# Second layer: the 1024-column modulation section summed on VectorE and GpSimd during the projections

**Profiler page.** The page is one execution under the profiler, slowest core; times in us unless marked ns, Lnnn a source line. Parts: engine busy times, 40 slices in busy tenths (PEclk is TensorE's granted clock), DMA queues, the critical chain, the costliest instruction groups (busy, mean ns, idle before and its releaser), DMA issues.

```text
span 784.2 us, 11547 instructions
## 1 busy us (share of the span) xinstructions
PE 759.6 (97%) x4960; PEld 410.0 (52%) x4967; DVE 356.6 (45%) x560; ACT 160.4 (20%) x368; POOL 58.2 (7%) x70
## 2 busy tenths in 40 slices
PE   6999999999999999999899999999999999999987
PEld 5655646886434443444245546788643444344424
DVE  0206899786422232132248956788732223213222
ACT  3111224504112111120021111460411211112002
POOL 0410052001100000000010005200110000000000
PEclk8999999999999999999999999999999999999999
DMA  8999699898999999999999970679979999999993
GB/s 313 369 357 409 237 386 410 315 390 327 426 409 427 426 419 424 424 420 425 421 398 401 387 287 8 250 286 393 387 303 399 427 426 419 424 427 417 425 421 148
DMA packets 52980, 289.45 MB, mean 369 GB/s; under 512 B 3448, under 2 KB 5808, under 8 KB 27840
## 3 DMA queue, kind: packets, MB, share of 16 engines
q1 hardware_dynamic: 51200, 285.30, 90.4%
q0 software_dynamic: 1488, 3.31, 1.3%
q10 hardware_dynamic: 240, 0.08, 0.0%
HBM read 286.31 MB, written 2.37 MB: 368 GB/s over the span
## 4 chain that ended last, share of the span: by engine, by line
PE 77%; DMA 12%; DVE 5%; SPq 3%; issue 2%; ACT 1%; POOL 0%; DVEq 0%; ACTq 0%
PE ps L1236 23%; PE ps L879 12%; PE ps L1266 12%; PE ps L1150 7%; DMA ring<-in_w_e_up 5%; PE ps L1220 4%; DMA ring<-in_w_e_down 4%; DMA ring<-in_w_mod 3%; PE ps L897 3%; PE ps L1281 2%; SPq L635 1%; PE ps L727 1%; DVE pT L1860 1%; PE ps L1248 1%; PE ps L1028 1%
## 5 line engine op out<-in xcount | busy, mean ns | idle before, releaser
L1236 PE MATMUL ps<-ring,xe 128*64 128x512 f32 x688 | 151.6, 594 | 4.2 <-DMA ring<-in_w_e_up 4.2
L879 PE MATMUL ps<-ring,hT 128*128 128x512 f32 (+1 forms) x320 | 125.7, 551 | 0.0
L1236 PEld LDWEIGHTS ps<-ring,xe 128*64 128x64 f32 x688 | 48.6, 137 | 105.1 <-issue 100.6
L2205 DVE COPY ye<-ps 64x512 f32<-64x512 f32 (+1 forms) x28 | 19.3, 689 | 163.7 <-PE ps L1266 163.5
L1266 PE MATMUL ps<-ring,exhid 128*32 128x512 f32 x736 | 92.3, 594 | 0.8 <-DMA ring<-in_w_e_down 0.6
L879 PEld LDWEIGHTS ps<-ring,hT 128*128 128x128 f32 x320 | 60.1, 190 | 60.7 <-issue 58.4
L1150 PE MATMUL ps<-hT,ring 128*128 128x256 f32 x256 | 57.1, 381 | 0.0
L2189 DVE RECIPROCAL exhid<-exhid 128x512 f32<-128x512 f32 x16 | 53.6, 3353 | 0.5
L2187 DVE TENSOR_SCALAR exhid<-exhid 128x512 f32<-128x512 f32 x16 | 6.8, 427 | 103.2 <-ACT exhid L1678 103.2
L1266 PEld LDWEIGHTS ps<-ring,exhid 128*32 128x32 f32 x736 | 26.0, 110 | 53.0 <-issue 49.4
L1150 PEld LDWEIGHTS ps<-hT,ring 128*128 128x128 f32 x256 | 48.0, 190 | 7.4 <-issue 1.0
(11 more groups left out here) (294 smaller groups left out, 867.0 us busy)
## 6 DMA issues: line engine op xcount, KB each, us to landing
ring<-in_w_mod SPq DMA_DIRECT2D x24, 2048.0 KB, 16.8
ring<-in_w_e_up SPq DMA_DIRECT2D x23, 2048.0 KB, 19.9
ring<-in_w_e_gate SPq DMA_DIRECT2D x20, 2048.0 KB, 22.8
ring<-in_w_e_down SPq DMA_DIRECT2D x19, 2048.0 KB, 23.1
beside<-in_w_e_gate SPq DMA_DIRECT2D x8, 2048.0 KB, 22.1
ring<-in_w_in SPq DMA_DIRECT2D x7, 2048.0 KB, 20.4
beside<-in_w_e_down SPq DMA_DIRECT2D x7, 2048.0 KB, 20.3
beside<-in_w_e_up SPq DMA_DIRECT2D x5, 2048.0 KB, 18.6
```

The costliest lines, as they stand in the source:

```text
L879: mm = pe.matmul(bank[:, 0:width], hT[:, k, b * P:(b + 1) * P], w[:, k, :], start=(k == 0), stop=(k == KD - 1))
L1236: mm = pe.matmul(bank[PLACES * j:PLACES * j + PLACES, :], xe[:, k, c:c + PLACES], w[:, j, i, :], start=(k == 0), stop=(k == KD - 1))
L2205: ins = dve.tensor_copy(ye[r, plane, 512:1024], bank[r, :])
```

**Starting point.**

- median of 3 runs: 786.34 us (785.84 to 786.58)
- profiled execution, its own time: 786.11 us
- its span: 784.2 us
- mean granted TensorE clock: 0.995
- PE busy: 759.6 us (97%)
- DVE busy: 356.6 us (45%)
- ACT busy: 160.4 us (20%)
- POOL busy: 58.2 us (7%)
- HBM: 368 GB/s over the span

**Task.**

```python
def _modulation(cond, w_mod, b_mod):
    m = (jax.nn.silu(cond) @ w_mod + b_mod)[:, None, :]
    return jnp.split(m, 6, axis=-1)

for l in range(DEPTH):                       # DEPTH = 2, once with c_ctx, once with c
    sh1, sc1, gt1, sh2, sc2, gt2 = _modulation(c, w_mod[l], b_mod[l])
    h = _rmsnorm(x, g_mix[l]) * (1 + sc1) + sh1
    (aq, ak, av), (mq, mk, mv, ig, lf), og = _project(h, w_in[l], ...)   # 1024 x 2832
    att = _block_attention(aq, ak, av)
    h_ml, fin_f, fin_b = _mlstm_bidir(mq, mk, mv, ig, lf, ...)
    x = x + gt1 * _mixer_out(att, h_ml, og, g_mh[l], w_out[l])
    h = _rmsnorm(x, g_ffn[l]) * (1 + sc2) + sh2
    x = x + gt2 * _moe(h, w_router, b_router, w_e_gate[l], w_e_up[l], w_e_down[l])
```

**Modification.** In the second layer, section 2 is no longer multiplied by TensorE. For the context tokens VectorE sums the eight weighted rows into `placesum[0]`, after its last rows of section 1 and ahead of the copy of `scanT`. For the latent tokens ScalarE makes the eight weighted rows one by one, in `place_products`, between its copies of the aq banks, and GpSimd adds them into `placesum[1]`, at the head of its work for the layer. TensorE adds up the partitions of both sums in `place_sums`, between the two halves of the mo projection. The two places in the mixer where TensorE multiplied the section get two and four warm matmuls (512 columns, bfloat16 zeros). The slot of the section's first half is released by the sums. VectorE waits for TensorE's reading of the sums before it writes over them in the rotary part.

```diff
+        placesum = (work[:, 0:D], work[:, D:2 * D])
+        placeprod = tuple(a[:, :, :].rearrange("p b n -> p (b n)")[:, 0:D] for a in (qkr, og))
...
 # SyncE, was_read
+                    elif i < section_slots(ml, ms) - 1 and (ml, ms) == (DEPTH - 1, 2):
+                        sp.wait_ge(placed_v, KD // section_slots(ml, ms) * (i + 1))
+                        sp.wait_ge(placed_a, KD // section_slots(ml, ms) * (i + 1))
...
 # TensorE
+                def place_sums():
+                    bank = begin(("modrow", l, 2))
+                    pe.wait_ge(placed_v, KD)
+                    pe.wait_ge(placed_p, KD - 1)
+                    for b in range(NB):
+                        for g in range(4):
+                            mm = pe.matmul(bank[32 * g:32 * g + 32, 0:D // 4], lone[:, 31 - b:63 - b],
+                                           placesum[b][:, g * D // 4:(g + 1) * D // 4], start=(b == 0), stop=(b == NB - 1))
+                    done(("modrow", l, 2), mm)
...
-                project("mo")
+                if l + 1 < DEPTH:
+                    project("mo")
+                else:
+                    project("mo", (0,))
+                    place_sums()
+                    project("mo", (1,))
...
-                        at = (0, 2, 4, 5) if l == 0 else (0, 4)
-                        if n in at:
-                            section_rows(l, 2, at.index(n))
+                        if l == 0 and n in (0, 2, 4, 5):
+                            section_rows(l, 2, (0, 2, 4, 5).index(n))
+                        elif l > 0 and n == 0:
+                            warm((("ST", 0), l), 2)
+                        elif l > 0 and n == 4:
+                            warm(("p10", l), 4)
...
 # ScalarE
+                def place_products(*ks):
+                    for k in ks:
+                        slot, n, _ = weights["mod", l, 2, k // 4]
+                        act.wait_ge(slot_landed[slot], 16 * (n + 1))
+                        w = slot_space(slot).rearrange("p (k n) -> p k n", k=4)[:, k % 4, :]
+                        if k == 0:
+                            act.wait_ge(h_v, HV_STEPS * l + 8)
+                        if k > 2:
+                            act.wait_ge(placed_p, k - 2)
+                        act.activation(placeprod[k % 2] if k else placesum[1], w, ACT.Copy,
+                                       scale=cT[:, NB * k + 1:NB * k + 2]).then_inc(placed_a, 1)
+
+                if l + 1 == DEPTH:
+                    place_products(0, 1, 2)
                 for b in range(NB):
+                    if l + 1 == DEPTH and b == 1:
+                        place_products(3, 4)
                     key = (("aq", b), l)
                     bank = full(act, key)
                     act.activation(qk[:, b, 0:NQ * HD], bank[:, :], ACT.Copy).then_inc(free(key), 1)
+
+                if l + 1 == DEPTH:
+                    place_products(5, 6, 7)
...
 # VectorE
                 section_sums(l, 1, SUM_TURNS[l][1])
+                if l + 1 == DEPTH:
+                    dve.wait_ge(h_a, HA_STEPS * l + 8)
+                    dve.wait_ge(h_v, HV_STEPS * l + 8)
+                    for k in range(KD):
+                        slot, n, _ = weights["mod", l, 2, k // 4]
+                        dve.wait_ge(slot_landed[slot], 16 * (n + 1))
+                        w = slot_space(slot).rearrange("p (k n) -> p k n", k=4)[:, k % 4, :]
+                        if k == 0:
+                            ins = dve.tensor_scalar(placesum[0], w, cT[:, 0:1], None, ALU.mult)
+                        else:
+                            dve.wait_ge(placed_v, k)
+                            ins = dve.scalar_tensor_tensor(placesum[0], w, cT[:, NB * k:NB * k + 1], placesum[0], ALU.mult, ALU.add)
+                        ins.then_inc(placed_v, 1)
                 key = ("scanT", l)
...
+                if l + 1 == DEPTH:
+                    full(dve, ("modrow", l, 2))
                 turned = work[:, 0:QW].rearrange("p (h d) -> p h d", d=HD)
...
 # GpSimd, head of the layer
+                if l + 1 == DEPTH:
+                    for k in range(1, KD):
+                        pool.wait_ge(placed_a, k + 1)
+                        if k > 1:
+                            pool.wait_ge(placed_p, k - 1)
+                        pool.tensor_tensor(placesum[1], placesum[1], placeprod[k % 2], ALU.add).then_inc(placed_p, 1)
```

More of the change, by code:

```diff
@@ L433, in build @@
         sum_step, late_step = sem("sum_step"), sem("late_step")
+        placed_v, placed_a, placed_p = sem("placed_v"), sem("placed_a"), sem("placed_p")
         def full(eng, key):
```

**After the run.** The edit cost 2.3% of the run time.

The changed kernel takes 804.07 us (median of 4, 803.29 to 804.22) where the kernel before takes 786.09 us (785.83 to 786.58): the ratio is 1.0226, with a 95% interval of 1.0211 to 1.0241. It is 18 us slower. The span of the profiled execution went from 784.2 to 802.4 us, and the mean granted clock of TensorE from 0.995 to 0.979 (0.983 to 0.987 in the three other executions of the changed kernel, which were not clearly faster: 803.29, 803.94 and 804.22 us against 804.20 us).

What follows compares the result with a forecast made beforehand. The prediction took TensorE to bound the second layer's projections, with its delay reaching the end nearly whole. It summed 786.3 + 15.3 (turns) + 0.7 (clock) - 0.5 (removed work) = 801.8 us and predicted 801.5 us, range 789 to 805.

Steps and rivals of the forecast that it cites:

- TensorE bounds this stretch, and a delay there reaches the end: Second layer's projections: TensorE runs without a gap, so delaying it in the mixer reaches the end nearly whole.
- The removed multiplications bring about 0.5 us: Second layer's mixer: 3.7 us of matmuls removed, 2.2 us come back; of 1.5 us less, about 0.5 us counts.
- VectorE alone would already be about 1.4 us late: Ahead of the scan's copy: eight passes need 10.2 us against 8.52 us idle, making TensorE about 1.4 us late.
- The two engines take turns, 1.3 + 2.0 = 3.3 us a step, 15.3 us in all: Ahead of the scan's copy: VectorE's passes and GpSimd's additions alternate over seven steps; TensorE loses 15.3 us.
- A lower clock could add 0.7 us: Behind TensorE's pause at the scan's copy: a lower clock could add 0.7 us.
- The strongest way to "not slower": No collision, 1.2 us passes fitting the idle time, full 1.5 us gained: 784.8 us; chances faster 0.05, within 0.2% 0.10.

**Why the prediction was right in its direction and size, and where one term missed.**

**Main cause.** The change put VectorE's eight passes and GpSimd's seven additions into the same stretch, ahead of a copy for which TensorE waits. When VectorE reads two float32 tensors from SBUF and GpSimd does too, they exclude each other for most of an operation. Together a pass and an addition cost 3.28 us; alone they last 1.28 and 2.35 us, and follow each other every 1.37 and 2.50 us. VectorE needed 23.95 us (459.83 to 483.78) instead of 10.5 us, and TensorE stood idle for 15.66 us instead of 0.41: some 15 of the 18 us, the rest being mostly a lower clock behind the wait. With GpSimd's additions left out the passes took 1.37 us and the kernel 790.06 us instead of 804.07. With the additions kept where they were and VectorE's sum moved to PSUM it took 794.73 us. With the additions put behind the passes it took 793.31 us. These three show the cause from three sides.

The Trainium skill, "SBUF — State Buffer", section "SBUF: two separate sides", says that a VectorE operation with two SBUF inputs and a GpSimd operation that reads SBUF compete for one shared pair of ports, and that whichever starts first holds it for the whole instruction. The traces agree in kind: collision with both operands in SBUF, none with the sum in PSUM. In size they show a little less than full exclusion: 3.28 us for the pair, against 1.28 + 2.35 = 3.63 us for the two durations alone.

**TensorE bounds this stretch, and a delay there reaches the end.** Right. Counted from the layer's first projection, the row maxima came 15.24 us later, the expert stage 19.36 us and the end of the span 18.8 us; the layer itself had begun 0.61 us earlier, so that the span is 18.2 us longer. The weight stream did not run ahead meanwhile: it fell to 1 GB/s.

**The removed multiplications bring about 0.5 us.** Right. The mixer behind the projections became 1.43 us shorter and the partition sums cost 1.00 us, which leaves 0.43 us. With VectorE's passes left out, the rest of the change took 785.42 us against 786.59, a gain of about 1 us.

**VectorE alone would already be about 1.4 us late.** Nearly right. Without GpSimd's additions TensorE's idle time rose from 0.41 to 2.17 us, by 1.8 us.

**The two engines take turns, 1.3 + 2.0 = 3.3 us a step, 15.3 us in all.** The turns are what happened; that the sum fits so well (15.24 us) is luck, for its errors cancel. An addition takes 2.35 us and not 2.0, since scaling GpSimd's 640-column operation of 1.24 us by its columns was the wrong model, and its 1024-column masking operation of 2.33 us the right one. Against that, a turn is shorter than the sum of its two durations. And VectorE's first multiplication, counted with 0.8 us, waited too and took 2.84 us, while the last of the seven passes, counted with 3.3 us, had no addition beside it and took 1.28 us.

**A lower clock could add 0.7 us.** This term missed. After the wait TensorE ran at 0.50 of its clock until past 490 us: 1.78 us in the row maxima and 2.75 us in the projections behind, 4.5 us in all. With warm matmuls in the wait both were gone and that stretch became 4.3 us shorter in the trace; the kernel's median fell only by 0.5 to 1.3 us, so how much of it counts at the end is not shown. No row of the kernel before shows the 0.7 us; it was a guess.

**The total, 801.5 us for a measured 804.07.** The forecast's own sum was 801.8 us, 15.5 us more than before; the profiled spans differ by 18.2 us. By the pieces of the traces the clock makes 3.8 us of the difference and the other two terms 0.0 us together, while the two stretches in which nothing was changed were 1.2 us shorter. So luck helped the total too: with 4.5 us for the clock the same sum gives 805.6 us, just beyond the 805 us at which its range ended.

**The strongest way to "not slower"**, no collision and passes of 1.2 us, did not come about: even alone the passes took 1.28 us and, each waiting for the one before it, came every 1.37 us.

**What to carry to other kernels.**

Before you move work to an idle VectorE or GpSimd, look at what the other one does at that time: two float32 SBUF operands on VectorE beside a two-operand GpSimd operation cost nearly the sum of both (3.28 us for 1.28 and 2.35 us here). If the work must overlap, give VectorE a PSUM operand, or split it by time. An engine's idle time ahead of a copy that TensorE waits for is room only for as long as the work fits (8.52 us here); what exceeds it is paid on the critical path, and a pause of TensorE can be paid again in a lower clock behind it.

**What the runs showed of the hardware.**

- A pause of 2.17 us was enough to be followed by a lower clock: without GpSimd's additions the row maxima behind it took 3.78 us instead of 2.00. With the additions put behind the passes, the pause was the same 2.17 us, but the maxima still took 2.00 us and only the projection after them was slower (15.73 instead of 14.04 us). The same pause cost 1.7 us in one kernel and 3.4 us in the other. A pause of 1.58 us behind 14 us of warm matmuls was not followed by a lower clock (1.00).
- The exclusion works in both directions and also holds for a one-operand VectorE operation from SBUF to SBUF: GpSimd's first addition took 3.61 us because a pass over 2048 columns was under way until 459.92 us, and the `TENSOR_SCALAR` after it took 2.84 us, against 0.75 us without GpSimd.
- `SCALAR_TENSOR_TENSOR` with its running sum in PSUM takes 0.75 us for 512 columns, so two halves (1.50 us) cost a little more than one pass of 1024 columns in SBUF (1.37 us).
